# Merging the projection of the pooled channels and the retention gate with the retention itself

## The edit

Pass 2 and the retention stage become one pass over the chunks. Its tiles go in the order of the backward scan (`ORDER`), and the backward state is carried in it; the forward state's scan moves into pass 0 and is stored for each chunk. p and g_r stay in SBUF; only the edge rows of p go to HBM, for the halo of the neighbours. A tile's projection has one pair of PSUM banks and one buffer of split activations, refilled in four pieces. The matmuls of the chunk are placed between the projection's. The mixed channels are stored from SyncE's queue. The exponential tables are made in pass 0 and kept in HBM over pass 1; the gate rows of the output projection are stored in the pass and loaded after it (`sp_gate_load`). Of the retention stage's removed lines, which the functions of before show, none are repeated here.

```diff
+ORDER = [CT - 1 - t for t in range(CT)] + [NT + CT - 1 - t for t in range(CT, NT)]
...
+        def pool_scan(e, m, j):
             if m == 0:
-                e.wait_ge(s_gate, 1)
+                e.wait_ge(s_set, 8)
+            ge(e, s_b_U, m - 1)
+            e.wait_ge(s_y, m + 1)
+            e.tensor_tensor(scan_k[j], by_head(y_out[:, j, 0:HB]), heads(k_dec[:, 0, :]), ALU.mult).then_inc(s_b_k, 1)
+        def pe_scan(e, m, j):
+            e.wait_ge(s_b_S, m + 1)
+            e.wait_ge(s_y2, m + 1)
             e.wait_ge(s_b_k, m + 1)
             for h in range(RH):
-                mm = e.matmul(back_U(j)[:, h, :], back_scaled(j)[:, h, :], x_in[:, j, HB + h * P:HB + (h + 1) * P],
+                mm = e.matmul(scan_U[:, h, :], scan_k[j][:, h, :], y_out[:, j, HB + h * P:HB + (h + 1) * P],
                               start=True, stop=True)
             mm.then_inc(s_b_U, 1)
-        def dve_back(e, m, j):
-            if has(m, 1, NT):
+        def dve_scan(e, m, j):
+            if m:
                 e.wait_ge(s_b_st[1 - j], 8 * (m + j))
             e.wait_ge(s_b_S, m + 1)
             e.wait_ge(s_b_U, m + 1)
             for h in range(RH):
-                ins = e.scalar_tensor_tensor(out=back_state(1 - j)[:, h, :], in0=back_state(j)[:, h, :],
-                                             scalar=c_dec[:, 1, h:h + 1], in1=back_U(j)[:, h, :],
+                ins = e.scalar_tensor_tensor(out=scan_state[1 - j][:, h, :], in0=scan_state[j][:, h, :],
+                                             scalar=c_dec[:, 0, h:h + 1], in1=scan_U[:, h, :],
                                              op0=ALU.mult, op1=ALU.add)
             ins.then_inc(s_b_S, 1)
...
+        kT_ps, sc_ps, o_ps, U_ps, dT_ps, fT_ps = [by_head(ps[:, b, :]) for b in (2, 3, 4, 5, 6, 7)]
+        mix_y = ps[:, 0:2, :]
...
+        def load_state(e, a):
+            ge(e, s_f_o, a - 1)
+            e.dma_start(st_in[a % 2][:, :, :], fwd_st[ORDER[a]]).then_inc(s_bs_in[a % 2], 16)
+        def store_edges(e, a):
+            e.wait_ge(s_y, base(MIX) + a + 1)
+            for side, first in enumerate((0, P - HALO)):
+                e.dma_start(p_edges[ORDER[a], side], p_own[first:first + HALO, a % 2, :]).then_inc(s_edge, 16)
+        def load_halo(e, a):
+            c = ORDER[a]
+            e.wait_ge(s_edge, 32 * min(a + 2, NT))
+            ge(e, s_f_dT, a - 1)
+            edge = EDGES.get(c, 0)
+            for side, (t, end) in enumerate(((c, 0) if edge == 1 else (c - 1, 1), (c, 1) if edge == 2 else (c + 1, 0))):
+                e.dma_start(halo_in[side * P // 2:(side + 1) * P // 2, a % 2, :],
+                            p_edges[t, end].rearrange("r (g c) -> (r g) c", g=PG)).then_inc(s_h_in[a % 2], 16)
...
+        def sp_mix(e):
+            e.wait_ge(s_cu, NU_C)
+            load_q(e, 1)
+            load_state(e, 1)
+            e.dma_start(pool_halo[:, :, :, :, :], A["pool_halo"]).then_inc(s_rc, 16)
+            def body(i, first, last):
+                for j in range(2):
+                    L = 2 * i + j
+                    if L:
+                        store_edges(e, L - 1)
+                        load_pg(e, L - 1)
+                    if has(L, 1, NT - 1):
+                        load_kv(e, L + 1)
+                        load_state(e, L + 1)
+                    if L >= 2:
+                        load_halo(e, L - 2)
+                        sp_store_mixed(e, L - 2)
+                    if L >= 3:
+                        sp_store_pool(e, L - 3)
+                    if has(L, 1, NT - 1):
+                        load_q(e, L + 1)
+                    for r, c in chunks_loaded(MIX, i, j):
+                        sp_weights(e, r, c)
+                    if L == 1:
+                        sp_gate_store(e)
+                    if L + 2 < NT:
+                        sp_load(e, MIX, L + 2, i + 1, j, False)
+                    else:
+                        sp_load(e, MIX + 1, j, 0, j, True)
+            pairs(MIX, body)
+            store_edges(e, NT - 1)
+            load_pg(e, NT - 1)
+            load_halo(e, NT - 2)
+            load_halo(e, NT - 1)
+            sp_store_mixed(e, NT - 2)
+            sp_store_pool(e, NT - 3)
+            sp_store_mixed(e, NT - 1)
+            sp_store_pool(e, NT - 2)
+            sp_store_pool(e, NT - 1)
+        def act_mix(e):
+            def body(L):
+                if L:
+                    ge(e, s_f_mixr, L - 1)
+                    if L == 1:
+                        for j in range(2):
+                            e.wait_ge(s_cst[j], columns_stored(NU_C, j))
+                    e.wait_ge(s_mm, 2 + base(MIX) + L)
+                    e.activation(g_r[:, :], mix_y[:, 1, :], ACT.Silu).then_inc(s_y2, 1)
+                if L < NT:
+                    if L == 0:
+                        e.wait_ge(s_mod, MOD_COLUMNS)
+                    ge(e, s_f_sc, L)
+                    e.wait_ge(s_f_T, L + 1)
                     e.activation(kT[:, :, :], kT_ps, ACT.Copy).then_inc(s_f_qkT, 1)
+                if L:
+                    act_piece(e, L, PIECES - 1)
+                    ge(e, s_f_rTT, L - 1)
+                    e.wait_ge(s_f_oc, L)
+                    e.activation(mix[:, :, :], o_cent[:, :, :], ACT.Square, scale=P ** -0.5).then_inc(s_f_sq, 1)
+                if L < NT:
+                    act_piece(e, L + 1, 0)
+                    act_piece(e, L + 1, 1)
+                if L:
+                    ge(e, s_f_rst, 16 * (L - 1))
+                    e.wait_ge(s_f_rTT, L)
+                    e.activation(mixT_r[:, :, :], fT_ps, ACT.Copy).then_inc(s_f_rTs, 1)
+                if L < NT:
+                    act_piece(e, L + 1, 2)
+                    for c in chunks_split(MIX, L // 2, L % 2):
+                        act_weights(e, MIX + 1, c)
+            for L in range(NT + 1):
+                body(L)
+            act_hi(e, MIX + 1, 1, 0, 1)
+        def sp_store_mixed(e, a):
+            e.wait_ge(s_f_rTs, a + 1)
+            e.dma_start(mixT[ORDER[a]][:, 0:RH, :], mixT_r[:, :, :]).then_inc(s_f_rst, 16)
+        def sp_store_pool(e, a):
+            e.wait_ge(s_f_mixp, a + 1)
+            e.dma_start(mixT[ORDER[a]][:, RH:, :], mixT_p[:, :, :]).then_inc(s_f_pst, 16)
...
+        def dve_mix(e):
+            e.memset(back_state[:, 0], 0.0).then_inc(s_f_S, 1)
+            def body(L, j):
+                if L:
+                    ge(e, s_f_dT, L - 2)
+                    ge(e, s_edge, 32 * (L - 2))
+                    if L == 1:
+                        for x in range(2):
+                            e.wait_ge(s_cst[x], columns_stored(NU_C, x))
+                    e.wait_ge(s_mm, 2 + base(MIX) + L)
+                    e.tensor_copy(p_own[:, 1 - j, :], mix_y[:, 0, :]).then_inc(s_y, 1)
+                    e.wait_ge(s_f_o, L)
                     e.tensor_reduce(head_sum[:, :], o_ps, AX.X, ALU.add).then_inc(s_f_sum, 1)
+                    e.wait_ge(s_f_sum, 2 * L - 1)
                     e.tensor_scalar(head_mean[:, :], head_sum[:, :], -1.0 / P, None, ALU.mult).then_inc(s_f_sum, 1)
+                    e.wait_ge(s_f_sum, 2 * L)
                     e.tensor_tensor(o_cent[:, :, :], o_ps, heads(head_mean[:, :]), ALU.add).then_inc(s_f_oc, 1)
+                    dve_piece(e, L, PIECES - 1)
+                    e.wait_ge(s_f_sq, L)
+                    e.tensor_reduce(head_var[:, :], mix[:, :, :], AX.X, ALU.add).then_inc(s_f_var, 1)
+                if L < NT:
+                    if L == 0:
+                        e.wait_ge(s_rc, 64)
+                    e.wait_ge(s_f_sc, L + 1)
+                    e.tensor_tensor(sc_masked[:, :, :], sc_ps, decay_mask, ALU.mult).then_inc(s_f_scm, 1)
+                if L:
+                    e.wait_ge(s_y2, base(MIX + 1, act_reads) - NT + L)
+                    e.wait_ge(s_f_rs, L)
                     for h in range(RH):
+                        ins = e.scalar_tensor_tensor(out=mix[:, h, :], in0=o_cent[:, h, :], scalar=head_rstd[:, h:h + 1],
+                                                     in1=g_r[:, h * P:(h + 1) * P], op0=ALU.mult, op1=ALU.mult)
+                    ins.then_inc(s_f_mixr, 1)
+                if L < NT - 1:
+                    e.wait_ge(s_f_S, L + 1)
+                    e.wait_ge(s_f_U, L + 1)
+                    for h in range(RH):
+                        ins = e.scalar_tensor_tensor(out=back_state[:, 1 - j, h, :], in0=back_state[:, j, h, :],
+                                                     scalar=c_dec[:, 1, h:h + 1], in1=U_ps[:, h, :],
                                                      op0=ALU.mult, op1=ALU.add)
                     ins.then_inc(s_f_S, 1)
...
+        def pe_out(e, a):
+            e.wait_ge(s_bs_in[a % 2], 16 * (a // 2 + 1))
+            ge(e, s_f_oc, a)
+            e.wait_ge(s_f_qd, a + 1)
+            e.wait_ge(s_f_scm, a + 1)
+            e.wait_ge(s_f_S, a + 1)
+            for h in range(RH):
```

(187 more changed lines are left out.)

609 lines of the change are left out of this document (252 added, 357 removed).

## The computation

```python
def even_mixer(h, hc, w_in, w_out, ...):
    q, k, v, g_r, p, g_p = split(h @ w_in)             # 4 heads of 128, 4 pool groups of 128
    q, k = rope(q), rope(k) * kscale
    o_f = retention_scan(q, k, v, log_g[0], sc_f, False, False)   # from the first tile to the last
    o_b = retention_scan(q, k, v, log_g[1], sc_b, True, True)     # from the last tile to the first
    ret = head_layernorm(o_f + o_b) * silu(g_r)
    pool = pool_mix(p, pool_w, pool_scale) * silu(g_p) # centred means of 2, 4, 8, 16 rows, minus the row
    return concat([ret, pool]) @ w_out

def step(s, qc, kc, vc):                               # a chunk of 128 rows
    sc = (qc @ kc.T) * intra
    o = sc @ vc + (qc * q_dec) @ s
    s = s * c_dec + (kc * k_dec).T @ vc
```

## Where the time went without the edit

| | |
|---|---|
| median, lowest, highest of 3 runs | 1724.28, 1723.63, 1805.44 us |
| the profiled execution, its time | 1724.75 us |
| its span on the slowest core | 1722.9 us |
| spans of the eight cores | 1707.5 to 1722.9 us |
| busy: PE, DVE, ACT, POOL | 1640.0, 901.3, 534.0, 588.1 us |
| chain that ended last, PE's share | 78%, of it line 1670 47% |
| DMA packets, MB, mean rate | 197150, 334.69 MB, 194 GB/s |

### One profiled run, no edit

How to read it: one execution, slowest core, us unless ns; L and a number is a source line. 1 busy time by engine, 2 the same in 40 slices (tenths; PEclk the granted TensorE clock), 3 DMA queues, 4 the chain that set the end, 5 groups by cost and what they waited for, 6 DMA issues and landing times.

```text
span 1722.9 us, 21817 instructions; the slowest of 8 cores (1707.5 to 1722.9 us)
## 1 busy us (share of the span) xinstructions
PE 1640.0 (95%) x8366; PEld 1376.6 (80%) x8366; DVE 901.3 (52%) x1400; ACT 534.0 (31%) x885; POOL 588.1 (34%) x551
## 2 busy tenths in 40 slices
PE   6899999999989998888999999999999999789997
PEld 1788888888978887888788888888888888678886
DVE  5765544787413322677422224444445555479972
ACT  2433332111124111122222233233222223278872
POOL 0322222333212112565244451111123333058863
PEclk9899999999999999999999999999999999999999
DMA  9677767887665546999455544554545546866631
GB/s 290 200 224 227 222 194 201 222 223 198 201 193 194 173 169 190 286 306 324 144 169 167 164 153 162 156 171 148 165 128 183 183 153 223 237 210 215 225 128 50
DMA packets 197150, 334.69 MB, mean 194 GB/s; under 512 B 14749, under 2 KB 115509, under 8 KB 196917
## 3 DMA queue, kind: packets, MB, share of 16 engines
q1 hardware_dynamic: 191286, 321.75, 60.9%
q10 hardware_dynamic: 5184, 9.44, 1.4%
q0 software_dynamic: 576, 2.10, 0.4%
HBM read 227.84 MB, written 105.39 MB: 193 GB/s over the span
## 4 chain that ended last, share of the span: by engine, by line
PE 78%; DMA 11%; DVE 4%; ACT 3%; issue 2%; SPq 1%; POOL 1%; ACTq 0%; DVEq 0%; POOLq 0%
PE ps L1670 47%; PE ps L1920 19%; DMA qg_in<-qg 2%; PE ps L2585 2%; PE ps L2598 2%; PE ps L2586 2%; PE ps L2557 2%; DMA back_in<-back_st 1%; DMA mixT<-mixT_s 1%; DMA y_out<-in_w 1%; PE ps L1643 1%; ACT prob L2666 1%; PE ps L995 1%; DMA w_raw<-in_w 1%; DMA ada<-in_ada_shift 1%
## 5 line engine op out<-in xcount | busy, mean ns | idle before, releaser
L1670 PE MATMUL ps<-whi,a_all 128*128 128x512 f32 x2432 | 671.5, 394 | 11.5 <-ACT y_out L1423 4.5
L1670 PEld LDWEIGHTS ps<-whi,a_all 128*128 128x128 f32 x2432 | 455.8, 190 | 105.7 <-issue 13.7
L1670 PE MATMUL ps<-wlo,a_all 128*128 128x512 f32 x1216 | 377.2, 392 | 0.0
L1920 PE MATMUL ps<-a_all,whi 128*128 128x512 f32 (+1 forms) x1280 | 317.9, 369 | 0.2 <-DVE y_out L1997 0.2
L1670 PEld LDWEIGHTS ps<-wlo,a_all 128*128 128x128 f32 x1216 | 229.8, 189 | 48.9
L1920 PEld LDWEIGHTS ps<-a_all,whi 128*128 128x128 f32 x1280 | 227.6, 189 | 40.2 <-DVE y_out L1997 0.4
L1920 PE MATMUL ps<-a_all,wlo 128*128 128x512 f32 (+1 forms) x640 | 183.4, 368 | 0.0
L1410 ACT ACTIVATE a_all<-a_raw 128x1024 fp32r<-128x1024 f32 x76 | 80.2, 1055 | 243.8 <-DVE a_raw L1512 216.3
L1519 DVE TENSOR_TENSOR a_all<-a_raw,a_all 128x1024 fp32r<-128x1024 f32 x76 | 102.1, 1343 | 73.5 <-ACT a_all L1410 73.4
L1920 PEld LDWEIGHTS ps<-a_all,wlo 128*128 128x128 f32 x640 | 116.0, 189 | 20.0
L1264 POOL TENSOR_TENSOR wlo<-w_raw,whi 128x1024 fp32r<-128x1024 f32 (+1 forms) x48 | 112.3, 2340 | 48.0 <-ACT whi L1278 46.9
(11 more groups left out here) (202 smaller groups left out, 2158.4 us busy)
## 6 DMA issues: line engine op xcount, KB each, us to landing
w_raw<-in_w SPq DMA_DIRECT2D x60, 512.0 KB, 6.4
x_in_s<-in_x_all SPq DMA_DIRECT2D x36, 512.0 KB, 6.8
k_st<-kT SPq DMA_DIRECT2D x16, 1152.0 KB, 10.1
hT<-a_raw SPq DMA_DIRECT2D x34, 512.0 KB, 3.6
a_raw<-hT SPq DMA_DIRECT2D x64, 256.0 KB, 5.2
gate_post<-in_ada_wT SPq DMA_DIRECT2D x32, 512.0 KB, 6.1
kv<-y_out SPq DMA_DIRECT2D x18, 512.0 KB, 6.8
a_raw<-hT SPq DMA_DIRECT2D x18, 512.0 KB, 5.7
```

The costliest lines, as they stand in the source:

```text
L1670: mm = e.matmul(y_ps[j][:, b, :], a[:, k, :], w[:, k, b * HB:(b + 1) * HB], start=(k == 0 and a is a_hi[j] and w is hi), stop=(k == KC - 1 ...
L1920: mm = e.matmul(y_ps[j][:, a, 0:nt * P].rearrange("p (t n) -> p t n", n=P), w[:, k, cols], a_all[:, 0:nt, x, k, :], start=(k == 0 and x == ...
```

## Expected

TensorE was taken as the bound, with only its idle time removable: 374 us before, less 326 for merged tiles and 15 for the scan, gains at most 33 us (1691); about 8 given back makes 1699 us, range 1689 to 1716.

## Measured

Slower: a run takes 1.5% more time than it did.

The changed kernel takes 1753.01 us (median of 4 runs, lowest 1746.11) against 1724.68 us: the ratio is 1.0153, 95% interval 1.0114 to 1.0192. It is 28 us slower. In some executions, whatever the kernel, the cores of one die or of both show a lower granted clock and take longer; such executions are left out of the ratios (here one of 1932.26 us, a die of it at 0.83), and where an experiment had few others the text gives the clock and reads the cores of the die that kept its own.

What follows compares the result with a forecast made beforehand.

Steps and rivals of the forecast that it cites:

- merged tile of 18.1 us: Merged pass: 10.9 us of projection matmuls plus about 7.2 us for a chunk's 33 small matmuls, at 0.89 us per eight records.
- about 8 us given back in waits: Expected loss from the 33 us gain: one pair of PSUM banks, tables and first loads just in time, gate rows loaded late.
- the scan moved into pass 0 adds 17 times 0.89 = 15 us: Pass 0: the forward scan moved there costs 0.89 us 17 times, 15 us in all.
- 48 had been estimated: Start of the pass to the output projection: 374 us before, 326 us with the merged tiles.
- The strongest other side: A repeating wait, for emptied banks or a DMA SyncE issues late: 4 us in 18 tiles, 1763 us; over 2% slower, chance 0.05.
- the emptied banks: Merged pass: the projection's one pair of PSUM banks is emptied behind the 2.7 us of output matmuls that end a tile.
- the tables and first loads: Start of the merged pass: tables and the first kv, q and state arrive just as it begins; part of the 8 us.
- the gate rows: Output projection: its gate rows are loaded only once it has begun; part of the 8 us given back.
- The forecast gain of 25 us: Whole kernel: at most 33 us gained, less about 8 us given back, for a time of 1699 us.
- the 326: Merged pass: 18 merged tiles of 18.1 us take 326 us.

## Afterwards

### Why the prediction was wrong

**What it said.** It forecast 1699 us, 25 us faster, and 1753.01 us was measured. It took TensorE as the bound before and after: a merged tile of 18.1 us, 15 us added by the forward scan's matmuls to pass 0, the first projection, and about 8 us given back in waits.

**The step that failed: "the scan moved into pass 0 adds 17 times 0.89 = 15 us".** That priced the scan by its matmuls and took pass 0 as still bound by TensorE. Pass 0 became a loop through VectorE, SyncE's queue and a store to HBM, with TensorE waiting. A tile took 15.6 us instead of 12.07, pass 0 took 245.4 us where the kernel before has 182.1, and the merged pass began 63.6 us later than its counterpart had. This is the main cause of the slower time. It is shown by one edit: with the same store issued one tile earlier the tiles came every 12.07 us, pass 0 took 196.3 us, and the kernel took 1707.67 us, 0.988 of the kernel before (0.9816 to 0.9944), where the changed kernel has 1.0153. The cost was neither the scan's work nor its traffic, which that kernel has too. As the price of the scan's work alone the 15 us were right: without the loop pass 0 was 14.2 us longer than before.

The code had it to be read. The scan step of tile L overwrites the buffer of state L-2, and its wait asks for that state's store to have landed; SyncE issues that store in tile L behind the wait for the activations of tile L+1, which VectorE makes just before the scan step. So VectorE's work up to the activations, four issues of SyncE, a landing of 6.5 us (the median of these stores) and the scan step stand one behind the other in every tile. The kernel before had the same double buffer and the same kind of wait for its backward state, and its stores took a median of 7.8 us to land, yet VectorE lost no time on them. There a state was stored one tile sooner after it was made, in a pass that loads its activations and has no store of them for SyncE to wait for; which of the two kept the loop open wasn't tested apart. The Trainium skill, DMA: Bandwidth & Descriptors, "Anatomy of one DMA", says that the wait until the last byte is confirmed in the target memory, and not the setup, makes most of a DMA's fixed cost of about 2 us on GpSimd's path; the 256 KB stores here, from SyncE, took 4.6 to 10.3 us to land, and what the traces show is the whole of it and not its parts.

**What held: the merged pass.** The idle time of TensorE there was gone, as forecast: busy 50.00 us of 50, and the stretch from its start to the output projection was 50.9 us shorter, where 48 had been estimated. That the two come so close is in part luck. Tiles took 17.48 us and not 18.1, about 11 us less over 18 of them, mostly because every group of four small matmuls had been priced at 0.89 us: four transposes run in 0.44 us, four records and not eight. A wait of 9.8 us at the start, which that estimate left to the 8 us given back, filled nearly the same time.

**The strongest other side** named in the prediction was a wait that repeats in every tile, and such a wait it was, but it was looked for in the merged pass, for the emptied banks or for SyncE's queue there. In the merged pass TensorE never waited but at its start. The repeating wait was in the pass that had got a few added lines.

**The 8 us to be given back** were too few: 9.8 us of waiting for the first kv tile at the start of the merged pass, and 9.5 us at the first tiles of the output projection, 6.0 of them idle time of TensorE. Of the three causes named, the tables and first loads were one; the emptied banks never held TensorE up, and the gate rows, for which VectorE waited 10.9 us in the changed kernel, did so only beside it: with the order of tiles changed VectorE still waited 7.5 us for them and TensorE no longer waited before the third tile. With the first kv tile loaded ahead of the tables and pooling matrices only about 3 us came back, since TensorE then waited 3.6 to 5.8 us for the first q. With the output projection's tiles from the third on read in the order in which they were mixed, 4 us came back (2.3 to 6.2 by core).

**The sum, without the loop.** The forecast gain of 25 us is about what the kernel with the earlier store has: 21 us by its ratio, and 28 and 25 us on the two chips where one die kept its clock (medians of that die's slowest core, 1691.7 against 1719.4 and 1695.9 against 1721.3 us). The end losses, larger than forecast, and the merged tiles, shorter than forecast, nearly cancel: in the changed kernel these were 11 us more than the 8 and 11 us less than the 326.

**The storing by SyncE** instead of ScalarE costs TensorE nothing inside the merged pass. Whether it is what costs at its end isn't known: the pooled channels have one buffer, so a store of 2.67 us and one of 3.31 us follow each other there whatever queue issues them, and a kernel with ScalarE's stores was not run.

### What to carry to other kernels

When a piece of work moves into a pass, write out each wait it brings as a loop: what must land, which queue issues it, what that queue waits for first, and whether that comes from the same engine. If the loop closes within one tile, its length is the tile's, whatever TensorE's share is. The remedy may cost nothing: a store issued as soon as its data exists, ahead of the queue's other waits, gave back about 47 us without another buffer. Where a store stands counts by the queue's order and not by the number of its tile: at the start of one tile and at the end of the tile before it is the same store. And the order in which one pass makes tiles should not end with the tile that the next one needs soon.

### What the runs showed of the hardware

Four fp32 transposes of 128x128 on TensorE take 0.44 us when dense, half of the 0.89 us of four fp32 products of the same size. The Trainium skill, TensorE: Matmul & The Clock Gate, "Terms", lists a transpose mode that is 4 times faster for FP32; against fp32 products of the same size the traces here show a factor of 2.

The small fp32 products cost no more between fp32r projections than in a stage of their own. In the merged pass TensorE was 50.00 us of 50 busy, at a granted clock of 1.00, with six groups of small matmuls in each tile of 17.48 us; four products took 0.89 us there, and in the retention stage of before they took the same (from 742.48 to 743.37 us).
